# Reordering a hybrid transformer kernel: mixer steps after pairs of weight halves, feed-forward turns inside the up product

## What was changed

`layer_order` gives the steps of all three lanes at one place and then two stream halves (one when mlstm's lane is done), and two halves before the first step instead of one. So all steps stand after s.1 or s.3. gla gets one empty step more: its first ACT part and its second DVE part come a step later, the turns on TensorE a step later, and what follows too; attention follows gla and so starts a step later. mlstm gets one empty step more between the exponentials of its gates (step 8) and the spread product (now step 10). Silu is taken in place from the evacuated chunk 3, without waiting for the normalised rows. The factor 64**-0.5 goes into the convolution's weights. In the feed-forward the turn of chunk cl stands behind the second half of up cl + 1, that of the last chunk behind the third half of the down product before it; chunks alternate between h_hi, h_lo and at_hi, at_lo. DVE adds X ahead of the last split of a layer. At the start, the splits of the first four halves stand behind the two scalings of x: one half after the first, three after the second.

```diff
 def layer_order():
-    gla = [None] * 3 + [0] * 2 + [1] * 6 + [2] * 4 + [3] * 3
-    mlstm = [7] * 10 + [8] * 4 + [9] * 8
+    gla = [None] * 4 + [0] * 2 + [1] * 6 + [2] * 3 + [3] * 4
+    mlstm = [7] * 11 + [8] * 4 + [9] * 8
...
     stream(2)
     order.append("narrow")
-    stream(1)
+    stream(2)
     while any(lanes):
-        for n, lane in enumerate(lanes):
+        for lane in lanes:
             if lane and made(lane[0][1]):
                 order += lane.pop(0)[0]
-            if n == 0 or n == 2 and lane:
-                stream()
+        stream(2 if lanes[2] else 1)
...
 def gla_pe(p, l):          # after the first product
-            yield
-            yield
-            yield
+            for _ in range(4):
+                yield
...
 def gla_act(a, l):
+            yield
             a.wait_ge("gla_abs", l + 1)
...
-            for _ in range(7):
-                yield
-            for t in range(NT):
-                yield
-                a.wait_ge("gla_normed", 2 * l + t + 1)
-                a.act(gtmp, chunk(3)[:, t, :], ACT.Silu, sem="gla_silu")
+            for _ in range(6):
+                yield
+            for t in range(NT):
+                evac_done(a, l, 3)
+                a.act(chunk(3)[:, t, :], chunk(3)[:, t, :], ACT.Silu, sem="gla_silu")
                 yield
...
 def gla_dve(v, l):
             v.stt(gE1, gB, -1.0, gB, ALU.mult, ALU.max, sem="gla_abs")
+            yield
+            yield
             v.wait_ge("gla_log", l + 1)
             v.stt(gB, gB, 0.0, gE1, ALU.min, ALU.subtract)
-            yield
...
-                v.tt(chunk(3)[:, t, :], gout, gtmp, ALU.mult, sem="gla_y")
+                v.tt(chunk(3)[:, t, :], gout, chunk(3)[:, t, :], ALU.mult, sem="gla_y")
...
 def mlstm_pe(p, l):
-            for _ in range(7):
+            for _ in range(8):
                 yield
             p.wait_ge("ml_exp", l + 1)
...
 def mlstm_act(a, l):
             a.act(emr, emr, ACT.Exp, scale=-1.0, sem="ml_exp")
             yield
+            yield
...
 def mlstm_dve(v, l):
-                if g >= 2:
-                    v.ts(qk[:, g, :], qk[:, g, :], float(MK) ** -0.5, None, ALU.mult, sem="ml_conv" if g == 3 else None)
...
             v.tt(emr, b_, u_, ALU.add, sem="ml_em")
             yield
             yield
+            yield
...
+        def hid_cols(i):
+            return (h_hi, h_lo) if i % 2 == 0 else (at_hi, at_lo)
...
 def up_pe(p, norm, relu_base, beside=None):
...
+                if beside and kt == 2:
+                    beside()
...
 def ff_pe(p, l):
             up_pe(p, 2 * l + 1, 0)
+            def turn(i):
+                p.wait_ge("ada_read", i)
+                hid_turn_pe(p, i)
             for cl in range(FF_CHUNKS):
                 i = FF_CHUNKS * l + cl
-                if i:
-                    p.wait_ge("ada_read", i if cl else FF_CHUNKS * l)
-                hid_turn_pe(p, i)
                 if cl + 1 < FF_CHUNKS:
-                    up_pe(p, None, 2 * i + 2)
+                    up_pe(p, None, 2 * i + 2, lambda: turn(i))
                 hid_ready(p, i)
-                for k, _ in enumerate(down_pe(p, 4, cl == 0, cl == FF_CHUNKS - 1)):
+                for k, _ in enumerate(down_pe(p, 4, *hid_cols(i), cl == 0, cl == FF_CHUNKS - 1)):
                     if k == 1:
                         ada_pe(p, i)
+                    if k == 2 and cl + 2 == FF_CHUNKS:
+                        turn(i + 1)
...
 def ff_dve(v, l):
-                hid_turn_dve(v, i)
                 ada = ada_dve(v, i)
                 if cl + 1 < FF_CHUNKS:
-                    for _ in range(3):
+                    for half in range(CHUNK_HALVES):
+                        if half == 2:
+                            hid_turn_dve(v, i)
+                        if half == 3:
+                            hidden(i + 1)
                         spent_dve(v)
                         next(ada, None)
-                    hidden(i + 1)
+                else:
+                    whole(ada)
+                spent_dve(v, 3)
+                if cl + 2 == FF_CHUNKS:
+                    hid_turn_dve(v, i + 1)
+                if cl + 1 < FF_CHUNKS:
                     spent_dve(v)
-                    next(ada, None)
-                else:
-                    for _ in ada:
-                        pass
-                spent_dve(v, 4)
...
                 else:
-                    v.wait_ge("used", v.half)
+                    v.wait_ge("used", v.half + 1)
...
+            spent_dve(v)
...
 def layer_act(a, l):
             for i in range(2):
                 raw_turn_act(a, 2 * l, i, lay("g1"))
+                if l == 0:
+                    for h in (range(1), range(1, SPLITS))[i]:
+                        split_hi(a, h)
...
 def layer_dve(v, l):
                 raw_turn_dve(v, 2 * l, i, lay("g1"))
+                if l == 0:
+                    for h in (range(1), range(1, SPLITS))[i]:
+                        split_lo(v, h)
...
+                    v.ts(conv[:, 2:4, :], conv[:, 2:4, :], float(MK) ** -0.5, None, ALU.mult)
```

More of the change, by code:

```diff
@@ L96 @@
 gla_up gla_abs gla_log gla_cum gla_exp gla_turned gla_scaled gla_kt gla_ke gla_at gla_masked
-gla_kv gla_state gla_out gla_copied gla_var gla_rs gla_normed gla_silu gla_y
+gla_kv gla_state gla_out gla_copied gla_var gla_rs gla_silu gla_y
 rope_sq rope_var rope_scaled rope_done
@@ L933, in gla_dve @@
                 v.tt(o, o, st[:, 20:24].unsqueeze(2).broadcast_to([P, GH, GD]), ALU.mult)
-                v.tt(o, o, lay("gn").unsqueeze(1).broadcast_to([P, GH, GD]), ALU.mult, sem="gla_normed")
+                v.tt(o, o, lay("gn").unsqueeze(1).broadcast_to([P, GH, GD]), ALU.mult)
                 v.wait_ge("gla_silu", 2 * l + t + 1)
-                v.tt(chunk(3)[:, t, :], gout, gtmp, ALU.mult, sem="gla_y")
+                v.tt(chunk(3)[:, t, :], gout, chunk(3)[:, t, :], ALU.mult, sem="gla_y")
                 yield
         def gla_pool(g, l):
-            for _ in range(15):
+            for _ in range(16):
                 yield
@@ L1254, in mlstm_dve @@
                 for j in range(1, 4):
-                    v.stt(qk[:, g, :], pad[:, g, j:j + T], conv[:, g, j:j + 1], qk[:, g, :], ALU.mult, ALU.add)
-                if g >= 2:
-                    v.ts(qk[:, g, :], qk[:, g, :], float(MK) ** -0.5, None, ALU.mult, sem="ml_conv" if g == 3 else None)
+                    v.stt(qk[:, g, :], pad[:, g, j:j + T], conv[:, g, j:j + 1], qk[:, g, :], ALU.mult, ALU.add,
+                          sem="ml_conv" if (g, j) == (3, 3) else None)
                 yield
@@ L1344, in mlstm_pool @@
         def mlstm_pool(g, l):
-            for _ in range(17):
+            for _ in range(18):
                 yield
@@ L1470, in mix_dve, with up_pe @@
                         go()
-        def up_pe(p, norm, relu_base):
+        def hid_cols(i):
+            return (h_hi, h_lo) if i % 2 == 0 else (at_hi, at_lo)
+        def up_pe(p, norm, relu_base, beside=None):
             for kt in range(0, KD, 2):
@@ L1481, in up_pe, with down_pe @@
                              tell0=kt == KD - 2)
-        def down_pe(p, nk, first, final):
+                if beside and kt == 2:
+                    beside()
+        def down_pe(p, nk, hi, lo, first, final):
             accs = [[PS[:, 2 * t, :], PS[:, 2 * t + 1, :]] for t in range(NT)]
@@ L1488, in down_pe @@
                 if not (final and k == nk - 1):
-                    product(p, accs, h_hi, h_lo, k, [(0, W), (W, D)], first and k == 0, False, True)
+                    product(p, accs, hi, lo, k, [(0, W), (W, D)], first and k == 0, False, True)
                     yield
@@ L1495, in down_pe @@
                     for t in range(NT):
-                        for i, (x, w) in enumerate(((h_hi, wh), (h_hi, wl), (h_lo, wh))):
+                        for i, (x, w) in enumerate(((hi, wh), (hi, wl), (lo, wh))):
                             done = i == 2 and t == NT - 1
@@ L1511, in hid_turn_act @@
         def hid_turn_act(a, i):
+            hi, _ = hid_cols(i)
             for b in range(2):
                 a.wait_ge("hid_turned", 2 * i + b + 1)
-                a.act(h_hi[:, 2 * b:2 * b + 2, :].rearrange("p k t -> p (k t)"), PS[:, SPARE[b], :], sem="hid_hi")
+                a.act(hi[:, 2 * b:2 * b + 2, :].rearrange("p k t -> p (k t)"), PS[:, SPARE[b], :], sem="hid_hi")
         def hid_turn_dve(v, i):
+            hi, lo = hid_cols(i)
             for b in range(2):
                 v.wait_ge("hid_hi", 2 * i + b + 1)
-                v.tt(h_lo[:, 2 * b:2 * b + 2, :].rearrange("p k t -> p (k t)"), PS[:, SPARE[b], :],
-                     r32(h_hi[:, 2 * b:2 * b + 2, :].rearrange("p k t -> p (k t)")), ALU.subtract, sem="hid_lo")
+                v.tt(lo[:, 2 * b:2 * b + 2, :].rearrange("p k t -> p (k t)"), PS[:, SPARE[b], :],
+                     r32(hi[:, 2 * b:2 * b + 2, :].rearrange("p k t -> p (k t)")), ALU.subtract, sem="hid_lo")
         def hid_ready(p, i):
@@ L1591, in ff_act @@
```

(14 more changed lines are left out.)

## What the kernel has to compute

```
hn = rms_norm(x, norm1_g);  proj = hn @ w_in          # 10 chunks of 512 columns, 6 gate chunks, 24 narrow columns
y_gla   = rms_norm(gated_linear_attention(q, k, v, log_a), g) * silu(g_g)
y_moba  = softmax_attention(rope(norm(q)), rope(norm(k)), v)            # 8 heads, causal
y_mlstm = rms_norm(matrix_lstm(conv4(l_q), conv4(l_k) * 64**-0.5, l_v, log_i, log_f), g) * sigmoid(l_o)
gates = sigmoid(br_gate + gate_b)
x = x + (gates[0]*(y_gla @ w0) + gates[1]*(y_moba @ w1) + gates[2]*(y_mlstm @ w2)) @ w_out
x = x + square(relu(rms_norm(x, norm2_g) @ w_ff1)) @ w_ff2              # 1024 -> 4096 -> 1024
```

## Where the time went without the edit

| | |
|---|---|
| median of 3 runs | 1720.77 us (1712.77 to 1722.6) |
| the profiled execution | 1723.85 us |
| its span, first to last instruction | 1722.0 us |
| PE busy | 1573.1 us, 91% |
| DVE, ACT, POOL busy | 1177.6, 874.6, 130.5 us |
| mean granted TensorE clock | 0.95 of 2.4 GHz |

### Profiler output for the unedited kernel

One profiled execution on the slowest core, in us unless ns is written; L12 is line 12 of the kernel. 1 busy time (PEld: TensorE's weight loads), 2 busy tenths in 40 slices (PEclk: granted clock), 3 DMA queues, 4 the chain that ended last, 5 costly groups with the idle time before them and its releaser, 6 DMA issues.

```text
span 1722.0 us, 19901 instructions
## 1 busy us (share of the span) xinstructions
PE 1573.1 (91%) x7224; PEld 1265.7 (74%) x7224; DVE 1177.6 (68%) x1519; ACT 874.6 (51%) x1132; POOL 130.5 (8%) x133
## 2 busy tenths in 40 slices
PE   5998999999998898999999998787796999999995
PEld 4786777878886686677878886666685788777774
DVE  4786666767776687566767777546365555789985
ACT  5534556454444544466454443334533444777873
POOL 0352000000000254000000000000000000000000
PEclk8999999999999999899999999888897999999998
DMA  6443343476665343243467765513213454799991
GB/s 259 157 148 114 124 143 123 171 275 262 246 258 212 129 159 122 100 146 116 159 228 274 279 258 215 217 55 120 74 49 119 169 189 171 266 348 354 352 359 55
DMA packets 45440, 326.06 MB, mean 189 GB/s; under 512 B 5280, under 2 KB 5280, under 8 KB 6688
## 3 DMA queue, kind: packets, MB, share of 16 engines
q1 hardware_dynamic: 38304, 278.94, 45.1%
q0 software_dynamic: 4608, 33.56, 5.0%
q10 hardware_dynamic: 2432, 12.30, 1.9%
HBM read 323.73 MB, written 1.05 MB: 189 GB/s over the span
## 4 chain that ended last, share of the span: by engine, by line
PE 58%; issue 27%; DVE 9%; ACT 4%; DMA 1%; POOL 1%; ACTq 0%; DVEq 0%; POOLq 0%; SPq 0%
PE PS L147 54%; PE PS L152 3%; ACT w_hi L161 1%; ACT S L161 1%; DVE w_lo L168 1%; DVE PR L168 1%; DVE S L168 1%; DVE G L168 1%; DVE MS L168 1%; DVE qk L179 1%; DVE S L179 1%; POOL st L205 1%; DMA stage<-wall 0%; DVE st L187 0%; ACT L161 0%
## 5 line engine op out<-in xcount | busy, mean ns | idle before, releaser
L168 DVE TENSOR_TENSOR w_lo<-stage,w_hi 128x1024 fp32r<-128x1024 f32 x532 | 652.7, 1232 | 393.2 <-ACT w_hi L161 384.8
L161 ACT ACTIVATE w_hi<-stage 128x1024 fp32r<-128x1024 f32 x532 | 561.0, 1059 | 582.7 <-PE PS L147 576.5
L147 PE MATMUL PS<-w_hi,a_hi 128*128 128x512 f32 x1088 | 451.9, 415 | 35.7 <-ACT PR L161 21.2
L147 PE MATMUL PS<-w_lo,a_hi 128*128 128x512 f32 x1088 | 434.3, 399 | 0.0
L147 PE MATMUL PS<-w_hi,a_lo 128*128 128x512 f32 x1088 | 433.6, 399 | 0.0
L147 PEld LDWEIGHTS PS<-w_hi,a_hi 128*128 128x128 f32 x1088 | 211.0, 194 | 91.7 <-ACT PR L161 24.6
L147 PEld LDWEIGHTS PS<-w_hi,a_lo 128*128 128x128 f32 x1088 | 210.2, 193 | 46.9
L147 PEld LDWEIGHTS PS<-w_lo,a_hi 128*128 128x128 f32 x1088 | 211.1, 194 | 41.3 <-issue 1.2
L147 PE MATMUL PS<-w_hi,h_hi 128*128 128x512 f32 (+1 forms) x480 | 193.3, 403 | 9.7 <-issue 6.0
L147 PE MATMUL PS<-w_lo,h_hi 128*128 128x512 f32 (+1 forms) x480 | 188.5, 393 | 0.0
L147 PE MATMUL PS<-w_hi,h_lo 128*128 128x512 f32 (+1 forms) x480 | 188.0, 392 | 0.0
(11 more groups left out here) (240 smaller groups left out, 1477.8 us busy)
## 6 DMA issues: line engine op xcount, KB each, us to landing
stage<-wall SPq DMA_DIRECT2D x170, 1024.0 KB, 4.9
stage<-wexp SPq DMA_DIRECT2D x96, 1024.0 KB, 4.9
PR<-wada POOLq DMA_DIRECT2D x32, 1024.0 KB, 9.0
G<-gate_b ACTq DMA_DIRECT2D x2, 1536.0 KB, 7.1
PR<-rows ACTq DMA_DIRECT2D x1, 2048.0 KB, 9.4
lsm<-small ACTq DMA_DIRECT2D x3, 563.0 KB, 3.6
X<-x_in ACTq DMA_DIRECT2D x1, 1024.0 KB, 5.0
PR<-rows ACTq DMA_DIRECT2D x1, 1024.0 KB, 4.9
```

The lines of the kernel that those rows point to most:

```text
L147: ins = self.e.matmul(out, lhsT, rhs, start=start, stop=stop, skip_group_check=True)
L161: self.tell(self.e.activation(out, in_, func, **kw), sem, chain)
L168: self.tell(self.e.tensor_tensor(out, a, b, op), sem, chain)
```

## On the chip

Run time went down by 3.0%.

The changed kernel takes 1666.07 us (median of 4 runs, 1662.84 to 1668.48) against 1717.96 for the kernel before in the same comparison (1712.77 to 1722.6): ratio 0.9697, interval 0.9666 to 0.9727. It is faster by 3.0%; the forecast was 1678. The profiled execution took 1668.48 us.

What follows compares the result with a forecast made beforehand. TensorE, busy 91% of the span, bounds the kernel; only its waits and low clock can be won. -36.0 - 9.5 - 4.0 + 13.6 - 7.5 + 7.7 - 6.0 - 2.75 = -44.5, so 1678 us, range 1655 to 1704 (own 1668 to 1690).

Steps and rivals of the forecast that it cites:

- Mixers' idle time and the new waits: Mixers of both layers: all 18.0 us idle a layer removed, -36.0; new waits of 6.8 a layer, +13.6.
- The four waits and the gates': Mixers: TensorE's four waits for ACT to empty a PSUM bank (10.6 us) and for DVE's gates (2.2) shrink away.
- Clock: Mixers: half of what the stretches at 1.2 GHz cost (7.65 and 11.3 us) is won, -9.5; range 0 to 19.
- Pairs: Mixers: some 13 pairs of weight halves a layer win 0.15 us on each half, 2.0 a layer, -4.0.
- First feed-forward turn: Start of each feed-forward: the 2.89 us wait for hid falls to 0.8 and its low clock goes, -7.5.
- Ada sums: Feed-forward chunks: turns moved into the up product make DVE's ada sum 0.55 us late, seven chunks a layer, +7.7.
- Last chunk and layer end: End of each layer: turn waits go, a 3.1 us ada wait comes, X sums start sooner; 3.0 an end, -6.0.
- Start: Kernel start: reordered splits give the first half's weights 4.6 us sooner; one half credited, -2.75, ends 1 and 4.6.
- Conv scale: Mixers: two scalings of qk leave DVE, which has slack, so 0; worth 1.8 us a layer if uncovered.
- Table load: Linear attention's second step on ACT: wait of 0.9 us without a drain, 3.7 with the page's drain figure.
- the clean rival: Whole kernel: full clock credit, new waits halved, no ada wait, 1655 us; chance 0.20.
- w_lo as a releaser in the mixers: Sign of a wrong forecast: TensorE's waits in the mixers ended by DVE's low weight split, w_lo.

Runs made afterwards that it cites:

- the later sum: The changed kernel with TensorE taking each chunk's ada sum behind the third instead of the second half of the down product: 1648.09 us, ratio 0.9596.
- the later exponentials: The changed kernel with the three exponentials of matrix LSTM's eighth step taken by ACT in the ninth: 1664.21 us, ratio 0.9685.
- the fastest one: The kernel with the ada sums read a half later, plus ACT's Exp and Ln of matrix LSTM's forget gate in the seventh step, not the sixth: 1640.65 us.

## Looking back

### Why the prediction was right, and where its sizes were off

- **Mixers' idle time and the new waits** (-36.0 and +13.6, net -22.4). Measured: 18.03 idle in each layer became 5.41 and 3.70, net -27.0. The four waits and the gates' went, though the room of a pair is not the only cure: with Silu in place, longer lanes with single halves remove them as well. The new ones came where the prediction put them, and together smaller: in layer 0 0.62 for 0.9, 0.91 for 0.5, 1.05 for 2.6, and 1.91 + 0.77 for 2.8; in layer 1 only 0.43, 1.05 and 1.94. The 1.91 and the 0.77 come near the 2.8 partly by luck, for only the 0.77 hangs on the hold in the eighth step that the prediction named. The 1.91 comes from the hold in the sixth. Before, that hold ended in the 1.29 us wait for w_hi at 133.40; the prediction took it off with the 18.0 as a whole, without asking who ended it.
- **Clock** (-9.5, half of what the low stretches cost). This term was mis-sized most. 15.30 and 22.57 busy us at the low clock cost 18.9; now one stretch of 3.40 costs 1.7: -17.2. In layer 0 none stands behind the waits that were left in this execution; in others one does (last section).
- **Pairs** (-4.0). The mixers shrank by 48.5 in all; idle and clock explain 44.2, so 4.3 are left for the pace. That is a remainder; no run measured it by itself.
- **First feed-forward turn** (-7.5). The wait went from 2.89 to 0.72, against a predicted rest of 0.8. With the low stretch that stood behind it before, 3.32 busy us at half speed, that is 7.7 between the two profiles. Against the old feed-forward in the new kernel it is 4.4: that kernel waits 2.93 at the same place and the granted clock stays at 1.00 behind it, so the clock part does not follow from the wait alone.
- **Ada sums** (+7.7). A chunk is 24.41 instead of 23.82 long, 0.59 x 14 = +8.3: the step held, and the later sum shows it by undoing it.
- **Last chunk and layer end** (-6.0). The new wait is 2.25 where 3.1 was reckoned, and the turns' wait fell from 3.82 to 0.76, with 1.00 for a_hi coming behind it. With the feed-forward stages 0.35 and 1.17 longer than the old ones in the new kernel, -4.4 and +8.3 leave -2.4 for the ends. The 3.6 that are missing are less than what the low stretches behind the long ada wait cost in the two layers (10.2 us at half speed, 5.1); that these are the reason was not shown.
- **Start** (-2.75): 3.84 between the two profiles; with the old order in the new kernel the narrow products begin at 25.52, 3.07 later, and the runs show 2.0. **Conv scale** (0): 0.
- **Table load.** The first wait came out at 0.62 us, near the 0.9 of the sum without a drain. In the rows above, the ACTIVATE behind the load at 116.80 starts at 118.09, 1.29 later; the drain that the Trainium skill (ScalarE: Activation LUTs, What ACT_TABLE_LOAD costs) adds to a load does not show here either.

The sum on the scale of the profiled execution was 1679.4, and it took 1668.48: 4.6 of the 10.9 come from waits that were smaller than bounded, 7.7 from the clock, 1.4 from the start and the pairs, and the feed-forward, 2.9 won instead of 5.8, gives 2.9 back. The median lies just under the forecast's own range (1668 to 1690), on the side of the clean rival: nearly its full clock credit came and the new waits were smaller, but the ada waits, which it ruled out, were there. Of the signs of a wrong forecast, one did appear: w_lo as a releaser in the mixers. It is one wait a layer and not one a pair. What starts a low stretch stays open (below), and so does what the earlier X sums are worth by themselves, which was not tried.

### What to carry to other kernels

When engines run strictly ordered queues, look for the step in which one engine stands and waits for another with others' work behind it; move the waiting instruction to the step in which its result is needed, not to the one in which its input is made. Parts that cure the same wait do not add, so test each with the others in place before giving it a price. And when work is put ahead of a reduction on an engine without slack, move the reader of that reduction by as much: here the reordered feed-forward won nothing by itself, and this small follow-up gave 18 us.

### What the runs showed that was not expected

The same wait at the same place starts a stretch at the low clock in one execution and not in another. Windows behind TensorE's wait of 1.91 us in layer 0's mixers, in the changed kernel and then in the one with the later sums, whose mixers are the same:

```profile
128.93:132.40 3.47, 3.47 (x15) 2.90 (x16) 3.24 (x9) 0.00 (x0) 0.00 (x0) 1.00 0.33 52
```

```profile
129.80:133.20 3.40, 3.40 (x10) 2.67 (x9) 3.08 (x10) 0.00 (x0) 0.00 (x0) 0.51 0.38 113
```

TensorE waited 1.91 us before each, ended by the same w_lo; 2.4 GHz was granted behind the one, 1.2 behind the other, for 3.4 us, 1.7 lost. In the eight kernels with pairs, longer lanes and this wait, two layers each, it measures 1.91 to 1.96 us all sixteen times, and a low stretch follows ten times. Part of the 1.7 comes back: where the clock stayed full, TensorE waits another 0.76 to 0.79 for ACT's bank 12 us later (not with the later exponentials), and where it fell, that wait is absent. So a wait has a price of its own length, and a second one that a single trace can't tell: against the kernel with the later sums, the fastest one has 4.2 us less idle time in its mixers (4.69 and 3.68 became 2.56 and 1.59) and two stretches of 3.4 at half speed less, together 7.6, and the runs show 7.4.
